# Hybrid streaming encoder step: two memory-gate pairs leave attention without activation, eight probability tiles, two cumulative-sum tiles

### Which function is being tuned?

```python
q, k, v, f, g_fox, b_gate, c_gate, h_in, g_conv, mq, g_mem = jnp.split(x @ w_in, offs, axis=-1)
logf = log_sigmoid(f + fox_bf);  u = c_gate * h_in
# A: 12 heads of 128, causal
s = q @ k.T * 128**-0.5 + cum(logf)[query] - cum(logf)[key]
o_fox = softmax(where(causal, s, NEG_INF)) @ v
# B: y = b_gate * (causal width-3 convolution of u, per channel)
# C: 4 heads of 256 into 256 memory tokens
o_mem = softmax(mq @ mk.T * 256**-0.5) @ mv
y_fox  = (o_fox  * silu(g_fox))  @ w_fox_out
y_conv = (o_conv * silu(g_conv)) @ w_conv_out
y_mem  = (o_mem  * silu(g_mem))  @ w_mem_out          # g_mem is what the change treats
g1, g2, g3 = split(sigmoid(x @ w_merge + b_merge), 3)
y = layernorm(2**0.25 * x + (g1 * y_fox + g2 * y_conv + g3 * y_mem) @ w_o)
```

### Which lines change?

- MG 2 and MG 3 (`h >= 2`) write plain copies of their projections to the scratch tensor in place of Silu. In the convolution stage, `silus` activates each loaded tile `sg` of the 12 memory units concerned, in place, after the Silu table has been called for.
- The ring of probability tiles `pt` grows from 6 to 8, and the ring of `cq` shrinks from 3 to 2, so that a block's `cq` is loaded when the second-last block before it (of the blocks with 512 queries) is done with its own.
- `PVLAG`, the modelled delay before a product with v is emitted, goes from 1.5 to 3.5; a score bank counts as free 0.15 later (`SLAG`).
- In the output stage the last three loads of `a` are emitted from 9.0 on, 5.5 apart, in place of 14.0 on, 6.0 apart.

```diff
@@ c_mg
-        return Cons(end, FSILU, silu_mid)
+        return Cons(end, FSILU, silu_mid) if h < 2 else Cons(end)
@@
-    PVLAG = 1.5
+    PVLAG = 3.5
+    SLAG = 0.15
@@ att_kv
-        A.cq = R.ring("cq", 3, [128, 512], F32).items
+        A.cq = R.ring("cq", 2, [128, 512], F32).items
@@ att_init
-        A.pt = R.ring("pt", 6, [128, 512], BF16).items
+        A.pt = R.ring("pt", 8, [128, 512], BF16).items
@@ open_ld
-            (b.cq, b.rcq), dcq = A.cq[b.k % 3], A.d_cq[b.k % 3]
+            (b.cq, b.rcq), dcq = A.cq[b.k % 2], A.d_cq[b.k % 2]
-        cqp = prm[-3] if len(prm) >= 3 else A.none
+        cqp = prm[-2] if len(prm) >= 2 else A.none
@@ Att.step, Att.tile
-                if self.pos >= 6 and not self.ret[self.pos - 6].done:
+                if self.pos >= 8 and not self.ret[self.pos - 8].done:
-            p, rp = A.pt[k % 6]
+            p, rp = A.pt[k % 8]
@@ f2, g2, d3
-                    sf.set()
+                    E.later(SLAG, sf.set)
@@ munits, mem_unit
-            b.ld, b.qfree, b.fin = Flag(), Flag(), Flag()
+            b.ld, b.sl, b.fin = Flag(), Flag(h < 2), Flag()
         yield b.ld
+        yield b.sl
@@ convolution stage
+    def silus(c):
+        for b in munits[2 * c:2 * c + 2]:
+            if b.h >= 2:
+                when([b.ld], lambda b=b: E.op(ACT, 0.79, ACTF(b.sg[:], b.sg[:], AF.Silu), [b.rsg], [b.rsg], b.sl.set, AF.Silu))
         E.later(0.7, lambda: table(AF.Silu, None))
+        E.later(3.0, lambda c=c: silus(c + 1))
         E.loop(one(order3[2 * c + 1]))
@@ output stage
-        E.later(14.0 + 6.0 * i, lambda i=i: load_a(i, 2))
+        E.later(9.0 + 5.5 * i, lambda i=i: load_a(i, 2))
```

### What did one profiled run look like?

How to read it: one execution, slowest core, us unless ns; L and a number is a source line. 1 busy time by engine, 2 the same in 40 slices (tenths; PEclk the granted TensorE clock), 3 DMA queues, 4 the chain that set the end, 5 groups by cost and what they waited for, 6 DMA issues and landing times.

```text
span 3210.9 us, 58339 instructions; the slowest of 8 cores (3169.2 to 3210.9 us)
## 1 busy us (share of the span) xinstructions
PE 3103.2 (97%) x19938; PEld 1924.0 (60%) x19938; DVE 1519.5 (47%) x2163; ACT 1276.7 (40%) x2538; POOL 670.9 (21%) x822
## 2 busy tenths in 40 slices
PE   9999979999999998999999999999999899999998
PEld 5566646555555555666666666666666566666443
DVE  2211147688788884454545432212221344444565
ACT  1233376666666665444444444444444000000111
POOL 2000023434344442222222210000000000001233
PEclk9889999999999999999999999999999999999999
DMA  9657867788678756333333334444457976668952
GB/s 157 115 128 169 164 129 153 155 161 156 155 153 166 137 110 129 78 77 79 76 80 75 74 86 127 132 136 121 130 148 226 271 183 165 175 172 194 280 187 105
DMA packets 229849, 458.54 MB, mean 143 GB/s; under 512 B 69660, under 2 KB 123628, under 8 KB 222840
## 3 DMA queue, kind: packets, MB, share of 16 engines
q0 software_dynamic: 59776, 165.88, 31.7%
q1 hardware_dynamic: 169784, 288.93, 29.6%
HBM read 440.00 MB, written 163.08 MB: 188 GB/s over the span
## 4 chain that ended last, share of the span: by engine, by line
PE 82%; DMA 8%; issue 3%; ACT 3%; DVE 3%; SPq 1%; POOL 1%; DVEq 0%; ACTq 0%; POOLq 0%
PE bank L158 70%; PE bank L155 12%; DMA mb_scr<-mb 1%; DMA vT_o<-T 1%; DVE acc L185 1%; DMA xT<-xT 1%; DMA g_scr<-T 1%; ACT pt L175 1%; SPq L167 1%; DMA a<-a_scr 1%; DMA q_scr<-T 1%; DMA sg_scr<-T 1%; DMA mvv<-mv_scr 1%; DVE bank L193 1%; ACT L175 0%
## 5 line engine op out<-in xcount | busy, mean ns | idle before, releaser
L158 PE MATMUL bank<-xT,wsa 128*128 128x352 bf16 x3696 | 663.8, 315 | 6.0 <-DVE wsa L185 3.8
L185 DVE TENSOR_TENSOR T<-bank,es 128x704 f32<-128x704 f32 x237 | 210.9, 890 | 829.2 <-PE bank L158 774.6
L158 PEld LDWEIGHTS bank<-xT,wsa 128*128 128x128 bf16 x3696 | 361.6, 99 | 206.1 <-issue 8.6
L180 ACT ACTIVATE bank<-bank 128x352 f32<-128x352 f32 x711 | 319.9, 450 | 389.7 <-PE bank L158 383.8
L155 PE MATMUL bank<-a,ring 128*128 128x352 bf16 x3072 | 460.5, 313 | 9.1 <-DMA a<-a_scr 9.1
L155 PEld LDWEIGHTS bank<-a,ring 128*128 128x128 bf16 x3072 | 300.9, 98 | 168.6 <-issue 10.4
L158 PE MATMUL bank<-xT,psa 128*128 128x352 bf16 x1968 | 355.6, 316 | 0.0
L158 PE MATMUL bank<-xs,wsa 128*128 128x352 bf16 x1848 | 335.1, 316 | 6.8 <-ACT bank L180 6.8
L158 PE MATMUL bank<-xs,psb 128*128 128x352 bf16 x1824 | 329.4, 317 | 9.6 <-ACT bank L180 9.6
L158 PE MATMUL bank<-xT,psb 128*128 128x352 bf16 x1824 | 329.1, 317 | 0.0
L158 PE MATMUL bank<-xs,psa 128*128 128x352 bf16 x1776 | 319.2, 315 | 7.1 <-ACT bank L180 7.1
(11 more groups left out here) (171 smaller groups left out, 3349.0 us busy)
## 6 DMA issues: line engine op xcount, KB each, us to landing
g_scr<-T SPq DMA_DIRECT2D x72, 704.0 KB, 4.1
g<-g_scr SPq DMA_DIRECT2D x144, 352.0 KB, 4.9
psb<-w_in POOLq DMA_DIRECT2D x52, 512.0 KB, 9.3
psa<-w_in POOLq DMA_DIRECT2D x50, 512.0 KB, 7.1
x<-xp SPq DMA_DIRECT2D x16, 1024.0 KB, 6.2
y_p<-x SPq DMA_DIRECT2D x16, 1024.0 KB, 4.4
kT_o<-T SPq DMA_DIRECT2D x36, 352.0 KB, 6.0
vT_o<-T SPq DMA_DIRECT2D x36, 352.0 KB, 6.8
```

The source lines that it names most:

```text
L158: return lambda e: e.matmul(out, lhsT=lhsT, rhs=rhs, start=start, stop=stop, skip_group_check=True)
L180: return e.activation(out=out, in_=in_, func=AF.Copy)
L185: return lambda e: e.tensor_tensor(out=out, in0=in0, in1=in1, op=op)
```

### How long did it take before?

| what | before |
| --- | --- |
| times of 3 runs, us | 3193.09, 3198.99, 3281.09 |
| profiled execution, time / span of its slowest core, us | 3212.48 / 3210.9 |
| spans of the 8 cores, us | 3169.2 to 3210.9 |
| TensorE busy (share of the span) | 3103.2 us (97%) |
| VectorE / ScalarE / GpSimd busy | 47% / 40% / 21% |
| ScalarE table loads | 52, 66.7 us |
| chain that ended last | TensorE 82%, DMA 8%, issue 3%, ScalarE 3%, VectorE 3% |

### Did it help?

Change in run time: -0.63%.

The kernel after takes 0.9937 of the time before, with a 95% interval from 0.9911 to 0.9963; the medians of the executions compared are 3175.6 and 3196.0 us. Executions in which one half of the cores ran at a lower granted clock and took longer are left out of every comparison here, and as the profiled one of after is such (0.88 on cores 4 to 7, 0.99 on cores 0 to 3), after is read from its cores 0 to 3 alone.

A forecast was written before the change was run, and what follows sets the result against it. The prediction took TensorE to bound the kernel, with little idle time where the change acts. Its terms, 8 + 3 + 8 + 2 - 3 = 18 us, gave 3181 us, 8 times in 10 between 3160 and 3203 us.

The forecast's parts named there:

- The gates: Silu of MG 2 and MG 3 moved out of attention: 8 us back at MG 2, 3 us at MG 3.
- The smaller ring: Two cq tiles: cq, whose load takes 7.4 us to land, starts a block later; a cost of 3 us.
- the other parts: Later products with v and eight pt tiles, 8 us between 480 and 1190; earlier loads of a, 2 us.
- The opening pair: MG 2 at the start of attention, 400:480: fewer Silu/Exp table loads give 8 us back.
- The step that was too small: At MG 2, TensorE waited 7.0 us for exponentials and 4.1 us for bank copies; 8 us counted back, only idle time recoverable.
- The closing pair: MG 3 with the end of attention, 1200:1280: 3 us back, by the share of table loads.
- The twelve Silu that moved: In the convolution stage ScalarE has slack and the table is already loaded; nothing counted for them.
- The later products with eight tiles: Between 480 and 1190 TensorE waits 21.9 us for pt; later products with v should remove about 8 us.
- The step behind that term: The cq load takes 7.4 us to land and now starts a block later; 3 us set against the gains.
- The strongest way to the other side: Twelve heads' second blocks wait some 5 us for cq; a third of 60 us shows, no 480-1190 gain: about 3210 us.
- The earlier loads of a: In the output stage first products wait 9.1 us for a, mostly for earlier, unmoved loads; 2 us counted back.

The follow-up runs named there:

- the pacing alone: Kernel before with PVLAG 3.5 in place of 1.5, SLAG 0.15, eight pt in place of six and two cq in place of three; ratio 0.9976 (0.9961 to 0.9992).

### Why was the prediction right, and where its sum was not?

The prediction was about 3181 us, within 2%, in a range from 3160 to 3203 us; the runs compared have medians of 3175.6 us after and 3196.0 us before, a ratio of 0.9937 (0.9911 to 0.9963). The direction and its main cause were right. That the sum of 18 us came so near to the 20 us measured is in part luck. The gates brought some 16 us where the sum has 11. The smaller ring cost some 20 us where the sum has 3, and the other parts won some 24 us where it has 10, little of that where it was to come; these two nearly cancel.

The main cause of the gain is that the two memory-gate pairs no longer switch ScalarE between Silu and Exp inside attention. With this part alone (the gates alone) the kernel took 0.9949 (0.9931 to 0.9967) of the time before, and with Exp in place of Silu at the two pairs, every instruction in its place, 0.9943 (0.9922 to 0.9965): 24 of 52 loads of 1.283 us are gone. The whole change, at 0.9937, is not clearly apart from either.

- The opening pair was put at 8 us and measured 19 us (71.2 to 52.0 us with the gates alone). The step that was too small took 8 of the 11.1 us of waits for exponentials and bank copies and held that nothing but idle time could come back. The clock came back too: the granted clock of this stretch was 0.88 to 0.93 before and is 0.97 to 1.00 on cores 0 to 3 of after. On core 0 TensorE's idle time fell from 16.6 to 3.3 us, and its busy time for the same matmuls by some 7.5 us. With Exp in place of Silu, so with the loads alone gone, the stretch took 55.0 us. The deepest fall of the clock before (0.62 in one slice of 8 us on core 6) does not belong to the loads: it follows a gap in which TensorE waits 5.00 us for GpSimd. The Trainium skill, "TensorE: Matmul & The Clock Gate", section "What's actually happening", says that "the default state is throttled, and activity releases the throttle", and the trace agrees: 0.62 after the gap, 1.00 where the gaps are gone.
- The closing pair was put at 3 us by its share of the loads. It measured 10 us (206.2 to 196.2 us) with the gates alone, but only 2 us when the loads alone went away; there the loads are not what the share suggested.
- Not all of this reached the slowest core: the two stretches gained 29 us with the gates alone, the time some 16 us (0.51%).
- The twelve Silu that moved to the convolution stage were put at nothing, and no cost of them shows: 643.2 us before, 644.8 us with the gates alone, where single cores of either kernel differ by 7 us and more.
- The later products with eight tiles were put at 8 us, to be had between 480 and 1190, where no table is loaded. That did not come there: the K, V, Q stretch, from the first to the last K store of attention, takes 562.7 us before, 561.9 us with the later products, eight pt and two cq alone, and 562.1 us after. TensorE's waits for pt in it fell from 15.9 to 12.5 us (mean of the cores), but VectorE now stands 10.0 to 27.2 us for cq. With a third cq tile beside the eight pt these waits are gone, yet the stretch takes 561.2 us, 5 us less than the 566.0 us of the gates alone, and the waits for pt are back at 16.3 us.
- With the later products, eight pt and two cq alone the kernel took 0.9976 (0.9961 to 0.9992), and what it gained lies at the two gate pairs (71.2 to 64.4 us and 206.2 to 201.8 us), where moving the gates alone gains more. The kernel after with a third cq tile took 0.9873 (0.9840 to 0.9906), 0.76% or some 24 us less than the gates alone (0.9949), by the two intervals some 12 us more or less; these parts, the loads of a and the new order together bring that, and beside those 5 us the traces place 6 us of it in the convolution stage (644.8 to 638.7 us).
- The smaller cq ring was put at a cost of 3 us. Two cq tiles in the kernel before, and nothing else, cost 0.59% (1.0039 to 1.0080), some 19 us: six times the term. Beside the other parts it cost as much: 0.9937 for the whole change against 0.9873 with the third tile back.
- The step behind that term was right in kind: the load of the second block of a head starts a block later, and the short first block doesn't hide it. What was missed is where it lands: VectorE stood for up to 14.7 us at the operation that needs cq, and behind it ScalarE and the score banks, until TensorE had waited 10.85 us in one place. How much of the 19 us are such waits is open, since another ring changes the order of all operations.
- The strongest way to the other side named this ring, with a third of 60 us showing on TensorE and no gain between 480 and 1190. Both came near (some 19 us, and a stretch that stayed at 562 us); the time did not end at 3210 us, because the gates brought more than their term and the other parts won what they won mostly elsewhere.
- The earlier loads of a were put at 2 us. The wait for a was 7.6 us on core 0 before and is 5.6 us after, but 8.9 us on core 2 of after; no run isolated it.

Not settled: at the closing pair, whether the order or the shorter copies bring the 10 us; and what of the gain with three cq tiles is owed to the ring itself. In its traces the mean of the middle stretch stayed at 561 us, the convolution stage was 5 us shorter than in after (638.7 against 643.9 us), with no core waiting for the last store of MG 3 at its opening, and the slowest core was 9.0 us above the mean of the eight, against 20.5 us.

### What carries over to other kernels?

Where table switches make TensorE wait again and again, count the waits and also the clock that they cost: here the 16 loads of the opening stretch, 20.5 us of ScalarE, were worth 16 us of the span when they alone went away. But look up what ended each gap first, since the longest one was another engine's. Before a ring is made smaller to pay for another, ask which block has the shortest one before it to hide its load, and which engine will stand at that load with other work behind it. With the metric on the slowest core, compare the distance of the slowest core from the mean as well as the mean itself.

### What did the runs show of the hardware?

The load of cq (256 KB, the same in every head) took 3.1 to 19.6 us to land on core 2 of after, with a median of 8.1 us. The one on the chain was issued at 575.93 behind five transposing loads of about 1.25 us each on the same queue, and landed 16.13 us later. With three tiles hardly any such wait is left in 450:1010 (2.4 us on one core of one run); with two, the cores that waited longest for cq took, in the main, longest for K, V, Q (30.2 us and 573 us on one core, 10.4 us and 553 us on another, in the kernel with the pacing alone).

The clock of TensorE fell on core 6 of before after a slice in which it was busy for 2.11 of 8 us: the granted clock of the next slice was 0.62, most of it at 1.2 GHz. One store of 704 KB, the last one of MG 3, took 8.9 to 14.0 us to land on the eight cores with three cq and eight pt, and 16.1 to 21.3 us on cores 0 to 3 of after.
